# Decoder trunk on eight cores: loads at the seams in a new order, and DeltaNet's gates in steps between the convolutions

## What was changed

It changes the order and the room of loads, and cuts the gates' unit into steps:

- First norm: each tile of x has a slot of its own (`xt0` and the space of `obT`, `oRT` and of four rows of `mT`) and is loaded in two halves, all four at once; the constants' loads go out behind tile 0, and the small tables behind tile 3.
- Between layers and at the end: three slots, taken as 0, 1, 2, 0. Tile 0's load is issued after the seventh block of the merge, and tiles 1 and 2 when the merge's products are over. The final stores of a tile go out in four parts.
- The gates' unit (`dn_gates`) becomes a lane of seven steps in the plan of the DeltaNet stage; the first chunk waits for its last step.
- `mem_ld` is issued ahead of the attention stage's plan, `w_out`'s blocks load one merge block later, the sines are made after tile 1's norm, and two numbers of the planner change (1.0 to 0.93, 2.8 to 5.5).

```diff
-    def x_load(src, tc):
-        slot = P.count["x_i"] % 2
...
+    def x_load(src, tc, slot, parts=1, us=14.0):
...
+                if N["l"] < DEPTH:
+                    w = P.unit("x_st", l=N["l"] - 1, tc=tc, slot=s, ks=[(0, 8, N["x"][tc, 7])])
+                else:
+                    w = P.unit("x_st", l=N["l"] - 1, tc=tc, slot=s, ks=[(k, k + 2, ts[k + 1]) for k in range(0, 8, 2)])
...
         def load_lane():
             for tc in range(NT):
-                while tc >= 2 and tc - 2 not in N["ap"]:
-                    yield lambda: tc - 2 in N["ap"]
-                v = x_load(0, tc)
+                v = x_load(0, tc, tc, 2, 8.0 + 10.0 * tc)
                 N["slot"][tc] = v["slot"]
                 for k in range(8):
-                    N["x"][tc, k] = v["ld"]
+                    N["x"][tc, k] = v["ld"][k // 4]
+                if tc == 0:
+                    P.unit("gains")
                 yield ("pe", [], 0)
+            P.unit("small")
...
-        u = P.unit("dn_gates", l=l, w=w, ws=[w], ld=("dn_ld", P.t("dn_ld", 32)), p=product(), p2=None)
...
+    def gates_lane(D):
+        u, l = D["gates"], D["l"]
+        w = u["w"] = P.weight(("w_ab", l, C_DNA, 8), n=8)
+        yield ("pe", [], 1)
+        u["p"] = product()
+        P.unit("dg_ab", u=u, ws=[w], l=l)
...
+        P.est("pe", 3.6, [u["p"]["free"]], u["p"]["mm"])
+        yield ("dve", [u["p"]["mm"]], 0)
...
+        yield ("act", [u["t1"]], 0, "exp")
...
+        yield ("pe", [u["g"]], 1)
+        u["p2"] = product(3)
+        P.unit("dg_c", u=u)
...
+        u["over"] = True
...
-            return k - 100 if made / total < len(X["w"]) / 160 / 1.0 else k
+            return k - 100 if made / total < len(X["w"]) / 160 / 0.93 else k
...
-                P.at[u["sw"]] = P.at[u["t"]] + 2.8
+                P.at[u["sw"]] = P.at[u["t"]] + 5.5
...
     def x_lane(M, N):
         for tc in range(NT):
-            if tc == 1:
+            slot = (0, 1, 2, 0)[tc]
+            if tc == 0:
+                while M.get("dc", -1) < 6:
+                    yield lambda: M.get("dc", -1) >= 6
+            else:
                 while not M.get("mm_over"):
                     yield lambda: M.get("mm_over")
-                P.x_free[1] = [*(P.x_free.get(1) or []), M["last"][2]]
-            while tc >= 2 and (tc - 2 not in N["ap"]):
-                yield lambda: tc - 2 in N["ap"]
-            v = x_load(M["l"], tc)
+            if tc in (1, 2):
+                P.x_free[slot] = [*(P.x_free.get(slot) or []), M["last"][tc]]
+            if tc == 3:
+                while 0 not in N["ap"]:
+                    yield lambda: 0 in N["ap"]
+            v = x_load(M["l"], tc, slot)
```

More of the change, by code:

```diff
@@ L32 @@
 CW2 = TWO_PI - CW1
-CV = 12
+CV = 11
 BRANCHES = (1, 3, 2, 0)
@@ L266, in sp_ @@
         return ("s_pool", P.t("s_pool"))
-    def x_load(src, tc):
-        slot = P.count["x_i"] % 2
-        P.t("x_i")
-        u = P.unit("x_ld", src=src, tc=tc, slot=slot, st=P.x_free.get(slot), saved=P.x_saved.get(tc) if src else None)
-        u["ld"] = (f"x_ld{slot}", P.t(f"x_ld{slot}", 16))
+    def x_load(src, tc, slot, parts=1, us=14.0):
+        u = P.unit("x_ld", src=src, tc=tc, slot=slot, parts=parts, st=P.x_free.get(slot), saved=P.x_saved.get(tc) if src else None)
+        u["ld"] = [(f"x_ld{slot}{'ab'[j]}", P.t(f"x_ld{slot}{'ab'[j]}", 16)) for j in range(parts)]
         P.x_free[slot] = None
-        P.at[u["ld"]] = P.clk["pe"] + 14.0
+        for j in range(parts):
+            P.at[u["ld"][j]] = P.clk["pe"] + us + 5.0 * j
         return u
@@ L307, in rsqrt_lane @@
             P.est("act", 1.32, [p["mm"], u["free"]], u["rs"], "exp")
+            ts = []
             for k in range(8):
@@ L311, in rsqrt_lane @@
                 v["t"] = ("n_ap", P.t("n_ap"))
+                ts.append(v["t"])
                 P.est("dve", 0.8, [u["rs"]], v["t"])
@@ L316, in rsqrt_lane @@
             if N["save"]:
-                w = P.unit("x_st", l=N["l"] - 1, tc=tc, slot=s, after=[N["x"][tc, 7]] if N["l"] < DEPTH else [v["t"]])
-                w["st"] = (f"x_st{s}", P.t(f"x_st{s}", 16))
+                if N["l"] < DEPTH:
+                    w = P.unit("x_st", l=N["l"] - 1, tc=tc, slot=s, ks=[(0, 8, N["x"][tc, 7])])
+                else:
+                    w = P.unit("x_st", l=N["l"] - 1, tc=tc, slot=s, ks=[(k, k + 2, ts[k + 1]) for k in range(0, 8, 2)])
+                w["st"] = (f"x_st{s}", P.t(f"x_st{s}", 16 * len(w["ks"])))
                 P.x_free[s].append(w["st"])
@@ L323, in norms, with trig_lane @@
         return dict(l=l, save=save, x={}, slot={}, p={}, mm={}, ap={}, n=0)
-    def trig_lane():
+    def trig_lane(N):
         u = P.unit("trig_ld", ld=("tr_ld", P.t("tr_ld", 16)))
+        while 1 not in N["ap"]:
+            yield lambda: 1 in N["ap"]
         yield ("dve", [], 0)
         v = P.unit("trig", ld=u["ld"], v=[("tr", P.t("tr")) for _ in range(11)])
-        P.est("dve", 7.5, [], v["v"][10])
+        P.est("dve", 6.5, [], v["v"][10])
         yield ("act", [v["v"][10]], 0, "silu")
@@ L354, in deltanet @@
         ring["banks"] = (0, 1, 2, 3, 4)
-        w = P.weight(("w_ab", l, C_DNA, 8), n=8)
-        u = P.unit("dn_gates", l=l, w=w, ws=[w], ld=("dn_ld", P.t("dn_ld", 32)), p=product(), p2=None)
+        u = dict(l=l)
+        D = dict(gates=u, l=l, fill=[], fst={}, ring={}, q={}, k={}, v={}, z={}, lk={}, zr={}, qsq={}, out={}, qkv_free={}, xin={}, acc={},
+                 scratch={}, out_free={}, hist={}, S=None, q_conv=[], q_z=[], eg=[], fp={}, front=0, cps=[], taps=[], ks=[], norms=[])
+        weave(P, [gates_lane(D), scan_part(D), chunk_part(D, 0), chunk_part(D, 1), eg_lane(D), norm_lane(D), ksq_lane(D), silu_lane(D), cp_lane(D), tap_lane(D), z_lane(D), mm_lane(D), fill_ev_lane(D), fill_lane(D)])
@@ L357, in deltanet @@
+        barrier()
+    def gates_lane(D):
[4 more added lines that the diff above has]
+        P.unit("dg_ab", u=u, ws=[w], l=l)
+        u["ld"] = ("dn_ld", P.t("dn_ld", 32))
         w["done"] = u["p"]["mm"]
         P.over(w)
-        for nm in ("ab", ):
-            u[nm] = read(u["p"])
-        u["t1"], u["e"], u["ln"], u["rep"] = dv(), ac(), ac(), ac()
+        P.est("pe", 3.6, [u["p"]["free"]], u["p"]["mm"])
+        yield ("dve", [u["p"]["mm"]], 0)
+        u["ab"], u["t1"] = read(u["p"]), dv()
+        P.unit("dg_t", u=u)
+        P.est("dve", 0.4, [u["p"]["mm"]], u["t1"])
+        yield ("act", [u["t1"]], 0, "exp")
+        for nm in ("e", "ln", "rep", "b1", "b2", "beta"):
+            u[nm] = ac()
+        P.unit("dg_e", u=u)
+        P.est("act", 1.5, [u["t1"]], u["rep"], "exp")
+        yield ("dve", [u["rep"]], 0)
@@ L362, in deltanet @@
         u["g"] = dv()
-        u["b1"], u["b2"], u["beta"] = ac(), ac(), ac()
+        P.unit("dg_g", u=u)
+        P.est("dve", 0.2, [u["rep"]], u["g"])
+        yield ("pe", [u["g"]], 1)
         u["p2"] = product(3)
-        u["gc"], u["ed0"], u["egl"] = read(u["p2"]), read(u["p2"]), read(u["p2"])
+        P.unit("dg_c", u=u)
+        P.est("pe", 1.4, [u["g"], u["p2"]["free"]], u["p2"]["mm"])
+        yield ("dve", [u["p2"]["mm"]], 0)
+        u["gc"], u["ed0"] = read(u["p2"]), read(u["p2"])
@@ L366, in deltanet @@
+        P.unit("dg_v", u=u)
+        P.est("dve", 0.4, [u["p2"]["mm"]], u["ed0"])
+        yield ("act", [u["ed0"]], 0, "exp")
+        u["egl"] = read(u["p2"])
         u["edg"], u["egc"] = ac(), ac()
-        D = dict(gates=u, l=l, fill=[], fst={}, ring={}, q={}, k={}, v={}, z={}, lk={}, zr={}, qsq={}, out={}, qkv_free={}, xin={}, acc={},
-                 scratch={}, out_free={}, hist={}, S=None, q_conv=[], q_z=[], eg=[], fp={}, front=0, cps=[], taps=[], ks=[], norms=[])
-        weave(P, [scan_part(D), chunk_part(D, 0), chunk_part(D, 1), eg_lane(D), norm_lane(D), ksq_lane(D), silu_lane(D), cp_lane(D), tap_lane(D), z_lane(D), mm_lane(D), fill_ev_lane(D), fill_lane(D)])
@@ L370, in deltanet @@
-        barrier()
+        P.unit("dg_x", u=u)
+        P.est("act", 0.7, [u["ed0"]], u["egc"], "exp")
+        u["over"] = True
     def mm_lane(D):
@@ L520, in chunk_part @@
         for bt in range(4):
-            while not all((bt, h) in D["q"] for h in hs) or (bt >= 2 and bt - 2 not in D["out_free"]) or D["front"]:
-                yield lambda: all((bt, h) in D["q"] for h in hs) and (bt < 2 or bt - 2 in D["out_free"]) and not D["front"]
+            while not all((bt, h) in D["q"] for h in hs) or (bt >= 2 and bt - 2 not in D["out_free"]) or D["front"] or "over" not in D["gates"]:
+                yield lambda: all((bt, h) in D["q"] for h in hs) and (bt < 2 or bt - 2 in D["out_free"]) and not D["front"] and "over" in D["gates"]
             A = dict(l=l, bt=bt, g=g, hs=hs, par=bt % 2, prev=V, fp=D["fp"], out_free=D["out_free"].get(bt - 2, []))
@@ L806, in s_phase @@
                  kv={}, Sb={}, o={}, made=0, norms=[], robs=[], free={}, mq={}, mem=None, pn=[], pt={}, st=None)
+        X["mem_ld"] = u = P.unit("mem_ld", l=l)
+        u["ld"] = ("mem_ld", P.t("mem_ld", 16))
```

(84 more changed lines are left out.)

6 lines of the change are left out of this document (3 added, 3 removed).

## The computation

```python
for l in range(2):
    h = rmsnorm(x, norm_g[l])                      # x: (8, 2048, 1024) f32
    proj = einsum('bsd,de->bse', h, w_in[l])       # split into the inputs of all branches
    # gated DeltaNet: causal convolution of q, k, v (4 taps), silu, l2norm, then
    g_log = -exp(dn_a_log[l]) * softplus(dn_a + dn_dt_bias[l])
    beta = sigmoid(dn_b)
    o_dn = gated_delta_rule(cq, ck, cv, g_log, beta)     # chunks of 64; gc = cumsum(g) in a chunk
    # also: stick-breaking attention (8 heads), retention with rope (4 heads),
    #       attention into 256 normalised memory tokens (4 heads)
    merged = sum(gates[i] * (o_i @ w_br_i[l]) for i in range(4))
    x = x + merged @ w_out[l]
return rmsnorm(x, final_norm_g)
```

## Where the time went without the edit

| what | value |
|---|---|
| median of 3 executions | 2816.18 us (2814.94 the lowest) |
| profiled execution, its own time | 2813.46 us |
| its span on the slowest core (core 2) | 2811.9 us; the cores from 2787.2 |
| granted TensorE clock, mean by core | 0.937 to 0.941 |
| TensorE busy | 2426.3 us, 86% |
| VectorE busy | 1663.1 us, 59% |
| ScalarE busy | 1729.9 us, 62% |
| GpSimd busy | 495.0 us, 18% |
| DMA | 190.68 MB, mean 68 GB/s |
| chain that ended last | PE 55%, DVE 14%, issue 10%, ACT 9%, DMA 8% |

### Profiler output for the unedited kernel

One profiled execution on the slowest core, in us unless ns is written; L12 is line 12 of the kernel. 1 busy time (PEld: TensorE's weight loads), 2 busy tenths in 40 slices (PEclk: granted clock), 3 DMA queues, 4 the chain that ended last, 5 costly groups with the idle time before them and its releaser, 6 DMA issues.

```text
span 2811.9 us, 56639 instructions; the slowest of 8 cores (2787.2 to 2811.9 us)
## 1 busy us (share of the span) xinstructions
PE 2426.3 (86%) x18704; PEld 1148.7 (41%) x18704; DVE 1663.1 (59%) x2647; ACT 1729.9 (62%) x2589; POOL 495.0 (18%) x773
## 2 busy tenths in 40 slices
PE   2888889899899976999988889889888988599996
PEld 0344444444354422444433444444334443144442
DVE  3779983366445443555568898725654454255555
ACT  3657764587688896333346667538777889733322
POOL 1435432000000000111025344300000000011100
PEclk8889999999899997999989899999999999799998
DMA  5633312411322104443366231151222121154415
GB/s 149 101 51 53 50 23 69 80 37 39 66 43 50 43 32 98 75 78 74 103 166 101 39 55 31 36 113 24 59 45 55 37 52 40 40 109 87 83 47 180
DMA packets 121165, 190.68 MB, mean 68 GB/s; under 512 B 16448, under 2 KB 43328, under 8 KB 120896
## 3 DMA queue, kind: packets, MB, share of 16 engines
q0 software_dynamic: 51504, 80.40, 19.6%
q1 hardware_dynamic: 69392, 106.67, 12.2%
HBM read 216.02 MB, written 42.34 MB: 92 GB/s over the span
## 4 chain that ended last, share of the span: by engine, by line
PE 55%; DVE 14%; issue 10%; ACT 9%; DMA 8%; SPq 2%; POOL 1%; DVEq 1%; ACTq 0%; POOLq 0%
PE ps L2661 12%; PE ps L2651 12%; PE ps L2856 7%; PE ps L2673 4%; DVE s_dacc L2115 3%; PE ps L2694 2%; PE ps L2703 2%; PE ps L2681 2%; PE ps L2865 2%; PE ps L2712 2%; DMA s_rtw<-s_rtk 2%; ACT s_wv L1977 2%; PE ps L2463 2%; ACT s_ez L1963 2%; SPq L1727 1%
## 5 line engine op out<-in xcount | busy, mean ns | idle before, releaser
L2661 PE MATMUL ps<-s_hT,s_wb 128*128 128x512 bf16 x1920 | 512.5, 394 | 33.9 <-DVE s_rscm L2354 14.1
L2651 PE MATMUL ps<-s_hT,s_wb 128*128 128x512 bf16 x1536 | 362.8, 379 | 0.7 <-DVE s_macc L2403 0.7
L1963 ACT ACTIVATE s_ez<-ps 128x1024 f32<-128x1024 f32 (+2 forms) x320 | 286.0, 894 | 116.8 <-PE ps L2685 57.0
L1977 ACT ACTIVATE s_wv<-ps 128x1024 bf16<-128x1024 f32 (+2 forms) x320 | 284.0, 893 | 72.6 <-PE ps L2694 69.4
L2054 ACT ACTIVATE s_sg<-ps,s_bgh 128x512 f32<-128x512 f32 x192 | 129.4, 684 | 302.8 <-PE ps L2651 302.8
L1751 POOL DMA_DIRECT2D s_wb<-w_in x252 | 138.1, 549 | 957.7 <-PE ps L2651 258.4
L2266 DVE TENSOR_TENSOR s_run<-s_run,s_spb 128x1024 bf16<-128x1024 bf16 (+3 forms) x288 | 174.1, 605 | 222.3 <-ACT s_spb L1970 163.5
L1970 ACT ACTIVATE s_spb<-s_ez 128x1024 bf16<-128x1024 f32 (+2 forms) x320 | 298.0, 931 | 5.3
L2661 PEld LDWEIGHTS ps<-s_hT,s_wb 128*128 128x128 bf16 x1920 | 173.8, 100 | 246.7 <-issue 90.5
L2463 PE MATMUL ps<-s_hT,s_wb 128*128 128x512 bf16 x1024 | 250.5, 398 | 23.6 <-DMA s_wb<-w_in 10.3
L2115 DVE SCALAR_TENSOR_TENSOR s_dacc<-s_dxin,s_dncw,s_dacc 128x512 f32<-128x512 f32 x288 | 238.7, 840 | 25.8 <-ACT s_dacc L1875 13.8
(11 more groups left out here) (261 smaller groups left out, 3788.4 us busy)
## 6 DMA issues: line engine op xcount, KB each, us to landing
s_wb<-w_in POOLq DMA_DIRECT2D x252, 256.0 KB, 4.5
gs<-s_gst SPq DMA_DIRECT2D x64, 256.0 KB, 2.6
s_kg<-gs SPq DMA_DIRECT2D x64, 256.0 KB, 6.5
s_xt<-xT SPq DMA_DIRECT2D x4, 2048.0 KB, 12.3
s_oRT<-xT SPq DMA_DIRECT2D x4, 2048.0 KB, 9.7
zs<-s_zst SPq DMA_DIRECT2D x64, 128.0 KB, 1.9
s_zst<-zs SPq DMA_DIRECT2D x64, 128.0 KB, 2.5
s_rtw<-s_rtk SPq DMA_DIRECT2D x128, 64.0 KB, 2.0
```

Of the source, the lines that this page charges most:

```text
L1963: act.activation(out=ez[s][:, :, c0:], in_=pst[:, 2 * s:2 * s + 2, c0:], func=AF.Exp)._wait_ge(*S_(u["z"])).then_inc(SE("sb_e"), 1)
L1977: act.activation(out=wv[s][:, :, c0:], in_=pst[:, 2 * s:2 * s + 2, c0:], func=AF.Exp)._wait_ge(*S_(u["tri"])).then_inc(SE("sb_w"), 1)
L2651: i = pe.matmul(ps[b][:, :], lhsT=wb(w)[:, k, :], rhs=hT[:, k, tsl(u)], start=(k == 0), stop=(k == 7))
L2661: i = pe.matmul(ps[b][:, :], lhsT=wb(w)[:, k, :], rhs=hT[:, k, tsl(u)], start=(k == 0), stop=(k == 7))
```

## Expected

The prediction took the kernel as bound by TensorE through most of its length, with gains at idle seams: 10 + 7 + 2 + 11 = 30 us, so 2786 us, range 2766 to 2806 us.

## On the chip

Change in run time: -2.4%.

The changed kernel took 2746.7 us (median), the kernel before on the same chip 2815.56 us: a ratio of 0.9757, 95% interval 0.9735 to 0.978. It is faster by 2.4%, 69 us, where 30 us were forecast.

A forecast was written before the change was run, and what follows sets the result against it.

The forecast's parts named there:

- Attention stage: Attention stage of each layer: new order of fill work and rotated keys may shift some microseconds either way; counted as 0 us.
- the seams: Stretches where TensorE idles behind a transfer or a chain of small steps; all gains were expected there.
- the strongest danger: Attention stage: 0.93 draws fill work forward, leaving ScalarE-bound steps without products; 30 us a layer, ending near 2846 us.
- First norm: Start of the kernel: four slots and x loaded first remove waits of the constants' conversion and tile 3; 10 us.
- Gates in steps: Start of DeltaNet, both layers: 3.7 us of empty TensorE before the first convolution product closes; 3 to 4 us each, 7 together.
- if the convolutions carry it on: Condition on the gates' 7 us: the convolutions must pass on the gain from the closed gap at both layers.
- Middle seam: Between the layers: TensorE is busy 25.32 of 26 us beside store and reload, so only the tail shrinks; 2 us.
- end: Kernel's end: third slot has the last tile there in time, 7 us; last store a quarter tile, 4 more; 11 us.

## Afterwards

### Why the prediction was wrong

The main cause of the measured 69 us is one number of the planner, the time it assumes for the exchange of the rotated halves. Changed from 2.8 to 5.5 us on the kernel before and nothing else, it gave 38 us (ratio 0.9866); put back in the changed kernel it cost 43 us (0.991 against 0.9757). In the kernel before, the last of an exchange's four copies landed 3.9 to 6.2 us after the end of the tile, 4.1 us in the median of 32. VectorE works through a fixed order, and with the sum placed too early it stood still for 83.9 us in 30 waits on core 7 (78.3 us in 28 on core 2), and the work behind the sum waited too. With 5.5 it waits 12.8 us on core 7. With the copies left out and the order of 2.8 kept, the kernel took ratio 0.974, level with the changed kernel, so it was the wait, and not the order, that cost. Whether an estimate near the measured 4 us does as well as 5.5 was not tried.

Point by point, against the forecast sum 10 + 7 + 2 + 11 = 30 us:

- **Attention stage, counted as 0.** This is the step that failed. The prediction said that the new order might "shift some microseconds either way"; the stage got shorter by 36.8 and 32.6 us on core 7. The evidence stood on the page before, in the line of the chain that ended last: 2% of the span, about 56 us, in transfers of the exchanged halves (`s_rtw<-s_rtk`). The estimate's change was named in the diff right where that wait arises, and was passed over as a tuning constant.

```profile
PE ps L2661 12%; PE ps L2651 12%; PE ps L2856 7%; PE ps L2673 4%; DVE s_dacc L2115 3%; PE ps L2694 2%; PE ps L2703 2%; PE ps L2681 2%; PE ps L2865 2%; PE ps L2712 2%; DMA s_rtw<-s_rtk 2%; ACT s_wv L1977 2%; PE ps L2463 2%; ACT s_ez L1963 2%; SPq L1727 1%
```

- **The loads of w_out one merge block later, not priced.** The prediction placed everything but the two planning constants at the seams and gave this line no term. The wait of TensorE for the merge's first weights, 13.3 us in one merge, was also part of the attention stage's end. It came from queue order: the block for `w_out` had to wait for a barrier and held the branch weight behind it. With that line alone put back the changed kernel lost 19 us (0.9826).
- **The fill ratio 0.93, named as the strongest danger.** The prediction held that 0.93 could cost 30 us a layer. With 1.0 put back the kernel took 0.977, 4 us more, which is within the interval of the changed one (0.9735 to 0.978). The danger did not come: 0.93 cost nothing that was measured, and the last stretch of the attention stage is 3 to 4 us a layer shorter with it.
- **First norm, 10 us forecast.** It came out 3.9 us longer on core 7, and longer on all eight cores. The step that failed is that earlier transfers of x would be enough to shorten the stage. The loads were ordered as forecast and tile 0 was ready to be normalised at 26.56 us, but the small tables went last, landed at 43.7 us, and their conversion stands ahead of the first normalisation in VectorE's list, which began at 44.09 us (37.85 before). The sines, moved behind tile 1, then hold tile 2 for 4.8 us. I had followed the transfers and not the order of their consumers. That a later place of the conversion would give the 10 us was not tried.
- **Gates in steps, 7 us forecast.** The gap of 3.7 us did close: the convolutions' first product follows the gates' product at once. Yet with the gates put back in one piece the kernel was 15 us faster (0.9702, interval 0.968 to 0.9724, against 0.9735 to 0.978). The step that failed is the "if the convolutions carry it on": they did not. The DeltaNet stages were 390.3 and 393.9 us in steps and 382.7 and 384.8 us in one piece. New steps in the plan change the order of all that follows. In layer 0 on core 7 the same instructions kept TensorE busy for 331.8 us in steps and 326.3 in one piece, and VectorE for 327.2 and 322.6, and each was idle for 2 to 3 us more. Why the other order makes them longer stays open.
- **Middle seam 2 us, end 11 us.** Both held: 2.2 and 10.9 us on core 7, 2.0 and 12.5 us in the mean of the eight cores. At the middle the chain had shown a store and a reload, but TensorE was busy beside them; at the end it was idle for 6.8 of 30 us, and after the change for none.

The single runs do not add up to the whole: 38 to 43 us for the estimate, 19 for w_out's line, 11 and 2 at the seams, less 4 at the start and 15 for the gates, make 51 to 56 of the 69 us; 13 to 18 us stay open. The attention stages show where they lie (both layers, mean of the eight cores, profiled executions). Up to the last score product they took 1235.1 us before, 1192.5 with the estimate alone changed and 1182.2 in the changed kernel: 10 us there have no run of their own. From there to the merge they took 38.4, 50.8 and 16.4 us. Of these last 34.4 us, w_out's line put back returns 17.8 and the ratio put back 7.3, and 9 us are left. A part may be the earlier load of the memory tokens: ScalarE's wait for them went from 39.7 to 32.9 us over both layers on core 7. That was not tried by itself.

### What to carry to other kernels

Where engines run fixed orders made by a planner, its estimates for transfers are part of the kernel: compare each with the trace, over all its occurrences, from the last producer's end to the landing of the last copy (3.9 us and more here), not with the landing time of one copy (2.0 us). An estimate too short puts a consumer in front of work that could run. Whenever a load is moved, look at who waits for it in each engine's list and what stands behind it in the issuing queue: a block that waits for a barrier holds all loads behind it. And do not price a closed gap by its length alone where closing it changes the order of all the work behind it: here gaps of 3.7 and 4.7 us closed (core 7), and the stages took 7.6 and 9.1 us more than with the gates in one piece.

### What the runs showed of the hardware that was not expected

- An exchange by four copies of 64 KB between partitions of the same memory took 3.9 us at the least and 4.1 us in the median from the end of the tile to the last landing, and up to 6.2 us, though a copy lands 2.0 us after its issue in the median. The copies are issued in turn, with a median of 0.57 to 0.58 us for each issue and at most 1.65 us, so that the last went out 1.9 us after the tile. The Trainium skill, "DMA: Bandwidth & Descriptors", section "Anatomy of one DMA — SWDGE (gpsimd) path", puts the fixed cost of one DMA at about 2.0 us, for DMAs issued from GpSimd. These copies are issued from SyncE; their median of 2.0 us is the same, and the whole exchange takes twice that.
- Of eight halves of x tiles, 1 MB each and asked for at once, the later ones took long to issue: the two halves of the third tile occupied SyncE's queue for 15.79 us, those of the fourth for 5.57 us, so that the small loads behind them were issued only from 29.93 us on. This is how the timeline of SyncE's queue shows it:

```profile
8.49 15.79 SPq L1739 DMA_DIRECT2D s_oRT<-xT  x2
24.32 5.57 SPq L1739 DMA_DIRECT2D s_mT<-xT  x2
29.93 2.85 SPq L1716 DMA_DIRECT2D s_wout<-b_gate  x1
```
